# Feature-major residual and norms in a two-layer hybrid decoder trunk

## The edit

The residual lies with features on partitions, `h[128, 8, T]`, feature chunk c by position, and `x` and `y` are laid out so by the host, as are the weights, one contiguous piece each (`wts`). All projections but `v` write features by 512 positions, and a macro tile is worked in two halves (hf) of 512 positions. A norm (n is its number, 4 the final one) squares pairs of chunks on ScalarE (`sq`), adds them on VectorE (GpSimd for the next tile's input), sums over partitions by one f32 product with `mean1`, filled with 1/1024 (`ss`), takes Ln and Exp with scale -0.5 on ScalarE, and multiplies each of eight chunks by gain and root on VectorE (`xw`, or `fin` for the output). There are no transposes, no `junk`, no `ident`. A ring slot goes to the next piece when it is released. The input stage of layer 0 reads an own tile `xn0`. `alone` interleaves the second branch with the convolutions, and the convolutions of the first macro tile no longer wait for `wsT_in`.

```diff
+    def load(self, slot, old):
+        i = self.loaded
+        if i < len(PIECES):
+            self.loaded += 1
+            self.slot[i] = slot
+            self.add("w_in", i, piece=i, buf=slot, col=old)
     def release(self, i):
-        if i + NSLOT < len(PIECES):
-            self.add("w_in", i + NSLOT, piece=i + NSLOT)
+        self.load(self.slot[i], i)
+    def norm(self, n, mt, hf):
+        self.sums(n, mt, hf)
+        if n < 4:
+            self.rows(n, mt, hf)
+            return
+        for c in range(8):
+            self.add("fin", mt, hf, c, buf=(c // 2) % 3)
+            if c % 2 == 1 and mt + 1 < N_MT:
+                self.add("x_in", mt + 1, hf, c // 2)
+    def mlp(self, L, mt, first, side):
...
+            for hf in range(2):
+                for c in range(8):
+                    b = self.bank()
+                    self.add("w1", L, mt, fq, hf, c, bank=b, piece=wp[c // 4], buf=self.n_r % 3)
+                    self.n_r += 1
+                    n += 1
+                    if fq == 0 and n == 3:
+                        first()
...
+            for hf in range(2):
+                for d in range(8):
+                    self.add("w2", L, mt, fq, hf, d, bank=self.bank(), piece=p2[d // 4])
+                    n += 1
+                    if fq == 3:
+                        if d % 2 == 1:
+                            self.sq(2 if L == 0 else 4, mt, hf, d // 2)
+                        if hf == 1 and d == 2:
+                            self.norm(2 if L == 0 else 4, mt, 0)
...
+            self.out(mt, (lambda: self.norm(4, mt - 1, 1)) if mt else (lambda: None))
...
+            self.mlp(0, mt, lambda: self.norm(1, mt, 1), side)
...
         def tensor_program(pe):
+                if do == "ss":
...
+                        pe.wait_ge(summed.sem, summed["fold", n, mt, hf])
                     claim(b)
...
+                    pe.matmul(banks[b][:], lhsT=mean1[:], rhs=acc[:, 0, :], start=True, stop=True).then_inc(filled.sem, filled.done(k))
...
         def scalar_program(act):
+                    act.activation(out=dst, in_=part_, func=AF.Square).then_inc(squared.sem, squared.done(k))
+                elif do == "ss":
...
+                    act.wait_ge(filled.sem, filled[k])
+                    act.activation(out=rs[:, hf, :], in_=banks[b][:], func=AF.Ln, bias=eps[:, 0:1], scale=1.0).then_inc(rooted.sem, rooted.done(k + ("ln",)))
+                    act.wait_ge(rooted.sem, rooted[k + ("ln",)])
+                    act.activation(out=rs[:, hf, :], in_=rs[:, hf, :], func=AF.Exp, scale=-0.5).then_inc(rooted.sem, rooted.done(k))
...
-                            act.wait_ge(wsT_in.sem, wsT_in["wsT"])
...
         def vector_program(dve):
+                elif do == "sq":
...
+                    dve.tensor_tensor(out=acc[:], in0=acc[:], in1=sqt[pr % 2][:], op=ALU.add).then_inc(summed.sem, summed.done(k))
+                    if pr == 3:
+                        dve.wait_ge(summed.sem, summed[k])
+                        dve.tensor_tensor(out=acc[:, 0, :], in0=acc[:, 0, :], in1=acc[:, 1, :],
+                                          op=ALU.add).then_inc(summed.sem, summed.done(("fold", n, mt, hf)))
+                elif do == "xw":
...
+                    dve.scalar_tensor_tensor(out=dst[:, c, cols(hf)], in0=src, scalar=sm[:, SM_G + 8 * n + c:SM_G + 8 * n + c + 1],
+                                             in1=rs[:, hf, :], op0=ALU.mult, op1=ALU.mult).then_inc(normed.sem, normed.done(k))
```

More of the change, by code:

```diff
@@ L23 @@
 SM_G = 0
[L24 to L31, removed]
+SM_CB = 40
+SM_BU = 52
+SM_LNGV = 60
+SM_LNBV = 68
+SM_CAB = 76
+SM_LNG = 92
+SM_LNB = 108
+SM_N = 124
 class Signal:
@@ L115, in take, with sq, sums, rows @@
     def take(self, n):
-        self.pieces += n
-        return list(range(self.pieces - n, self.pieces))
-    def release(self, i):
-        if i + NSLOT < len(PIECES):
-            self.add("w_in", i + NSLOT, piece=i + NSLOT)
[L123 to L161, removed]
+        self.used += n
+        return list(range(self.used - n, self.used))
+    def load(self, slot, old):
[4 more added lines that the diff above has]
+            self.add("w_in", i, piece=i, buf=slot, col=old)
+    def release(self, i):
+        self.load(self.slot[i], i)
+    def sq(self, n, mt, hf, pr):
+        self.add("sq", n, mt, hf, pr)
+    def sums(self, n, mt, hf):
+        self.add("ss", n, mt, hf, bank=self.bank())
+    def rows(self, n, mt, hf):
+        for c in range(8):
+            self.add("xw", n, mt, hf, c)
+    def norm(self, n, mt, hf):
[8 more added lines that the diff above has]
+    def mlp(self, L, mt, first, side):
         for fq in range(4):
@@ L164, in mlp @@
             n = 0
[L165 to L178, removed]
@@ L192, in mlp @@
[L192 to L206, removed]
+            for hf in range(2):
+                for c in range(8):
+                    b = self.bank()
[4 more added lines that the diff above has]
+                        first()
+                    for go in side.get((fq, 0, n), ()):
+                        go()
+                    if hf == 1 and c % 4 == 3:
+                        self.release(wp[c // 4])
@@ new lines, in mlp @@
+            p2 = self.take(2)
+            n = 0
+            for hf in range(2):
[7 more added lines that the diff above has]
+                            self.norm(2 if L == 0 else 4, mt, 0)
+                    for go in side.get((fq, 1, n), ()):
+                        go()
+                    if hf == 1 and d % 4 == 3:
+                        self.release(p2[d // 4])
@@ L220, in glu @@
                 self.gated("glu", mt, m, hf, ps, pv)
-                if hf == 0:
-                    self.pop()
-                elif m % 2 == 1:
+                n += 1
+                if n == 2:
+                    behind()
+                if hf == 1 and m % 2 == 1:
                     self.add("to_x", mt, m // 2)
-            while self.pend and hf == 0:
-                self.pop()
         self.release(ps)
@@ L233, in free_in, with b_in, b_out @@
             self.release(p)
[L235 to L243, removed]
-    def b_branch(self, mt, m):
[L246 to L254, removed]
+    def b_in(self, mt, m):
+        self.add("c_halo", mt, m)
+        for hf in range(2):
+            self.gated("cv", mt, m, hf, self.pc, self.pbv)
+        self.add("c_halo_out", mt, m)
+        self.add("taps", mt, m)
+    def b_out(self, mt, m):
+        for hf in range(2):
+            self.add("bg", mt, m, hf, bank=self.bank(), piece=self.pbg)
+    def b_branch(self, mt, m):
+        self.b_in(mt, m)
+        self.b_out(mt, m)
     def conv(self, mt, m, pr):
@@ L275, in norm_silu, with out @@
             self.add("silu", mt, 4 * m + i)
-    def out(self, mt):
+    def out(self, mt, first):
         p2 = self.take(2)
-        cols = self.norm_cols()
+        n = 0
         bk = {}
         if mt == 0:
-            for tb in (4, 5, 6, 7, 0, 1, 2, 3):
-                for d in range(2):
+            for hf in (1, 0):
+                for d in range(8):
                     b = self.bank()
[L285 to L291, removed]
+                    if hf == 0:
+                        bk[d] = b
+                    self.add("out_b", mt, hf, d, bank=b, piece=p2[d // 4], buf="open" if hf == 0 else "add")
+        for hf in range(2):
+            for d in range(8):
                 if mt > 0:
-                    self.add("out", mt, tb, d, bank=self.bank(), piece=p2[d], buf="all")
-                elif tb < 4:
-                    self.add("out", mt, tb, d, bank=bk[tb, d], piece=p2[d], buf="rest")
-                else:
[L297 to L301, removed]
+                    self.add("out", mt, hf, d, bank=self.bank(), piece=p2[d // 4], buf="all")
+                elif hf == 0:
+                    self.add("out", mt, hf, d, bank=bk[d], piece=p2[d // 4], buf="rest")
+                else:
+                    self.add("out", mt, hf, d, bank=self.bank(), piece=p2[d // 4], buf="half")
+                n += 1
+                if n == 3:
+                    first()
+                if d % 2 == 1:
+                    self.sq(1, mt, hf, d // 2)
+                if hf == 1 and d == 2:
+                    self.norm(1, mt, 0)
+                if hf == 1 and d % 4 == 3:
+                    self.release(p2[d // 4])
     def alone(self, mt):
-        self.glu(mt)
+        self.glu(mt, lambda: self.norm(0, 0, 1))
         self.add("spatial_w")
@@ L317, in alone @@
             self.conv(mt, m, 1)
[L318 to L322, removed]
+        self.b_in(mt, 2)
+        self.ln_mm(mt, 2)
+        self.ln_mm(mt, 3)
         self.ln_var(mt)
-        self.add("taps", mt, 1)
-        self.add("ln_rstd", mt)
-        self.b_gates(mt, 1)
         self.norm_silu(mt, 0)
[L328 to L336, removed]
+        self.b_out(mt, 2)
+        self.norm_silu(mt, 1)
+        self.b_in(mt, 3)
+        self.norm_silu(mt, 2)
+        self.norm_silu(mt, 3)
```

(194 more changed lines are left out.)

659 lines of the change are left out of this document (270 added, 389 removed).

## The program it belongs to

```python
def rms_norm(x, g):
    y = x * lax.rsqrt(jnp.mean(x * x, axis=-1, keepdims=True) + RMS_EPS)
    return y * g

# layer 0: conv mixers
z = rms_norm(h, g0) @ w_in                  # 1024 -> 2560: a_val, a_gate, b_gate, c_gate, b_val
a = causal_depthwise_conv(a_val * sigmoid(a_gate), conv_a_w) + conv_a_b   # width 31
a = silu(layer_norm(a, ln_a_g, ln_a_b))
bo = b_gate * causal_depthwise_conv(c_gate * b_val, conv_b_w)             # width 3
h = h + concatenate([a, bo]) @ w_out
h = h + squared_relu_mlp(rms_norm(h, g1), w1[0], w2[0])
# layer 1: gated unit over chunks of 128 positions
u, v = split(gelu(rms_norm(h, g2) @ w_in1 + b_in))                        # 1024 -> 2 x 1024
sv = einsum("gts,bnsgc->bntgc", tril(w_s), layer_norm(v)) + b_s           # 8 groups
h = h + (u * sv) @ w_out1
h = h + squared_relu_mlp(rms_norm(h, g3), w1[1], w2[1])
y = rms_norm(h, final_norm_g)
```

## The kernel as it stood

| | us |
|---|---|
| median of 3 runs | 2801.23 (2800.58 to 2801.67) |
| the profiled execution | 2800.5, span of its slowest core 2799.0 |
| TensorE matmul busy | 2668.3 (95%) |
| VectorE, ScalarE, GpSimd busy | 1005.0, 923.6, 995.2 |
| `h` sums, VectorE L975, 128x512 | 691 ns each, 648 of them |
| transposed copy to `xnT`, VectorE L946, 128x1024 | 1218 ns each, 128 of them |
| squares for the norms, ScalarE L840, 128x1024 | 1053 ns each, 136 of them |
| transposes from `xnA`, TensorE L700 | 14.6 busy, 192 of them |
| idle of TensorE before L700, waits for `xn` | 25.4 |

### One profiled run, no edit

One profiled execution on the slowest core, in us unless ns is written; L12 is line 12 of the kernel. 1 busy time (PEld: TensorE's weight loads), 2 busy tenths in 40 slices (PEclk: granted clock), 3 DMA queues, 4 the chain that ended last, 5 costly groups with the idle time before them and its releaser, 6 DMA issues.

```text
span 2799.0 us, 39643 instructions; the slowest of 8 cores (2793.0 to 2799.0 us)
## 1 busy us (share of the span) xinstructions
PE 2668.3 (95%) x13424; PEld 1268.7 (45%) x13424; DVE 1005.0 (36%) x1549; ACT 923.6 (33%) x1524; POOL 995.2 (36%) x1217
## 2 busy tenths in 40 slices
PE   5669999999999999999999999999999999999998
PEld 3324444445544444444544444444454444444443
DVE  2353115552245123544253321454325421254123
ACT  3223236412234233632232413551223322264112
POOL 3114441413453433323343424341335334315423
PEclk9889999999999999999999999999999999999999
DMA  9554743565669674475767966546667875626653
GB/s 178 94 98 61 115 71 56 76 98 77 102 105 221 87 118 61 55 100 85 104 83 146 187 95 83 69 61 93 93 94 102 180 103 76 87 34 90 80 72 76
DMA packets 228068, 270.55 MB, mean 97 GB/s; under 512 B 20512, under 2 KB 210976, under 8 KB 225824
## 3 DMA queue, kind: packets, MB, share of 16 engines
q0 software_dynamic: 195744, 207.63, 55.2%
q1 hardware_dynamic: 32128, 60.39, 8.0%
HBM read 450.16 MB, written 17.04 MB: 167 GB/s over the span
## 4 chain that ended last, share of the span: by engine, by line
PE 86%; ACT 3%; issue 3%; DVE 3%; DMA 2%; POOL 1%; SPq 1%; DVEq 0%; ACTq 0%; POOLq 0%
PE bank L679 82%; PE bank L795 2%; PE bank L700 2%; DMA ring<-ev_w_in 1%; ACT arena L911 1%; SPq L1284 1%; DVE arena L1110 1%; ACT junk L919 1%; DMA arena<-convw 1%; ACT junk L840 1%; DVE arena L1007 1%; ACT arena L930 0%; PE bank L807 0%; SPq L1290 0%; POOL st L1233 0%
## 5 line engine op out<-in xcount | busy, mean ns | idle before, releaser
L679 PE MATMUL bank<-xnT,ring 128*128 128x512 bf16 x5888 | 1300.1, 381 | 22.7 <-DVE arena L1014 18.3
L679 PE MATMUL bank<-ring,arena 128*128 128x512 bf16 x5120 | 1133.1, 381 | 22.2 <-DVE arena L1014 15.3
L975 DVE TENSOR_TENSOR h<-bank,h 128x512 f32<-128x512 f32 x648 | 445.5, 691 | 1299.2 <-PE bank L679 1296.7
L679 PEld LDWEIGHTS bank<-xnT,ring 128*128 128x128 bf16 x5888 | 574.5, 98 | 713.3 <-issue 42.2
L679 PEld LDWEIGHTS bank<-ring,arena 128*128 128x128 bf16 x5120 | 498.9, 98 | 614.5 <-issue 36.1
L1228 POOL TENSOR_TENSOR arena<-arena 128x512 bf16<-128x512 f32 x512 | 551.4, 1082 | 318.7 <-ACT arena L905 317.4
L905 ACT ACTIVATE arena<-bank 128x512 f32<-128x512 f32 x512 | 304.6, 597 | 986.8 <-PE bank L679 956.1
L1149 POOL DMA_DIRECT2D ring<-w x128 | 117.3, 918 | 452.2 <-PE bank L679 450.9
L840 ACT ACTIVATE junk<-h 128x1024 bf16<-128x1024 f32 x136 | 143.2, 1053 | 209.1 <-DVE h L975 204.4
L946 DVE TENSOR_TENSOR xnT<-bank,sm 128x1024 bf16<-128x1024 bf16 x128 | 155.3, 1218 | 90.5 <-PE bank L700 74.4
L1167 POOL TENSOR_SCALAR st<-st 128x1 f32<-128x1 f32 x160 | 35.4, 221 | 380.5 <-ACT junk L840 378.6
(11 more groups left out here) (78 smaller groups left out, 1080.3 us busy)
## 6 DMA issues: line engine op xcount, KB each, us to landing
ring<-w POOLq DMA_DIRECT2D x128, 1024.0 KB, 13.5
ring<-ev_w_in POOLq DMA_DIRECT2D x18, 1024.0 KB, 17.3
arena<-convw POOLq DMA_DIRECT2D x16, 1152.0 KB, 11.5
h<-x SPq DMA_DIRECT2D x128, 128.0 KB, 5.6
ring<-od_w_in POOLq DMA_DIRECT2D x16, 1024.0 KB, 11.9
y<-arena SPq DMA_DIRECT2D x128, 128.0 KB, 3.9
arena<-x SPq DMA_DIRECT2D x96, 128.0 KB, 7.7
ring<-ev_w_out POOLq DMA_DIRECT2D x8, 1024.0 KB, 15.8
```

What stands on the lines that cost most here:

```text
L679: r = pe.matmul(banks[b][:], lhsT=lhs(kc), rhs=rhs(kc), start=start and kc == kcs[0], stop=stop and kc == kcs[-1])
L975: dve.tensor_tensor(out=h[:, tb, d * 512:(d + 1) * 512], in0=banks[b][:], in1=h[:, tb, d * 512:(d + 1) * 512], op=ALU.add).then_inc(hsum.s ...
```

## Measured

Change in run time: +6.7%.

The changed kernel takes 2982 to 2996 us against 2801.45 us before: ratio 1.0669, 95% interval 1.0628 to 1.0711. Only runs in which no die ran at a lower granted clock than the other are compared; two of the four of the changed kernel had such a die and are left out.

What follows compares the result with a forecast made beforehand. The prediction took TensorE, busy 95% of the span, as the bound. Its terms, -127 + 40 + 75 + 6, gave -6 us; settling slightly lower because the opening might give more, it forecast 2792 us, range 2735 to 2848.

Steps and rivals of the forecast that it cites:

- The direction: Whole kernel: slightly faster, 2792 us, with chances 0.52 faster, 0.10 within 0.2%, 0.38 slower.
- the price of the coarser norms: Stage seams: TensorE waits for norms ending per 512 positions in VectorE's program order, 5 us at each of 15, +75.
- 6 us at the end: End of the program: coarser pieces there too add 6 us.
- The opening: Program start: convolutions no longer wait for spatial weights, and weights come in contiguous runs; 25 us saved, perhaps more.
- Products for transposes: TensorE: 1,024 transposes removed, 60 us saved; 40 f32 products with ones added at 1.03 us each, about +40.
- The waits for the second branch: TensorE's waits behind L1014: half of 33.7 us expected to go, since the second branch is spread better.
- the seam from the first output projection into its MLP: Kernel before the change: TensorE was said never to pause across this seam, its transposes included.
- The way to the other side: Strongest case for slower: sums run at contended speeds and each seam costs 8 us, giving 2835 us; slower had chance 0.38.

## Review

### Why the prediction was wrong

**Main cause.** VectorE works residual sums, sums of squares and scalings of a half in one order, and in the changed kernel each sum of squares stands right behind the residual sum whose square it needs. VectorE waits there for ScalarE's square, 125 us in 92 waits outside the opening, and everything behind it comes late. TensorE waits 219 us at the products with ones (`mean1`), which need these sums, 168 us of it outside the opening. With the sums alone moved one pair later in VectorE's order, the 125 us became 8.5, TensorE's 168 us became 89, and the kernel took 2882 to 2885 us instead of 2982 to 2996. With the sums of squares taken off VectorE and GpSimd (bf16 squares, eight products) it took 2849 us, in one run; before the change 2801 us. So over half of the loss comes from the order on VectorE alone: it fell from 6.7% to 2.8%.

**The direction.** The forecast was 2792 us, slightly faster, from 127 us removed against 121 us added. The kernel became 6.7% slower, 181 to 194 us. The step that failed most is the price of the coarser norms: 75 us at 15 seams, and 6 us at the end, against 168 us measured in 26 waits. The opening, 44 us off, and the clock, some 35 us that were not in the sum (partly the same time), come next.

**The coarser norms, 5 us at 15 seams: mechanism right, size far off.** The prediction held that TensorE would wait because the scalings of the first half and the sums of the second stand in one VectorE order, some 12 us for eight scalings, five residual sums, three wide sums and a fold. That was too low already by its own rows: 8 x 0.75, 5 x 0.69, 3 x 1.28 and some 0.7 for the fold are 14 us, 8 of them behind the scalings. At the seam looked at, from 960.0 to 977.9 us, the chain took 17.9 us, 12.5 of them behind the scalings, and 4.4 us of these are VectorE's waits for the squares. The estimate had counted the operations in the chain, and not that VectorE would also sit idle inside it: with the sums one pair later the part behind the scalings took 8.4 us. And one wait was counted for each of 15 seams. The trace has 26 outside the opening, 168 us or 6.5 us each instead of 5, and half of that, 84 us, at three places: at every output seam between two macro tiles three waits in a row (18.7, 6.5 and 5.6 us at the first), since the final norm and the next one both pass there. Two stand at each seam behind the gated unit, 4 to 6 us each.

**The output stores were not seen.** With three buffers for four pairs, the fourth pair of scalings of the final norm waited 11.3 us for a store, in front of the residual sums. A fourth buffer alone gave 16 to 34 us; with the sums already off VectorE it gave nothing that can be told, and there VectorE's waits for loads of the next x rose from 19.6 to 63.0 us.

**The clock was left out.** A product with ones takes 1.02 us in a running stream and 2.04 us behind 24 of the 28 waits. From 930 to 935 us, about the product behind the wait of 18.7 us, the granted clock was 0.50, the lower level of 1.2 GHz; from 275 to 465 us, where TensorE never paused, it was 1.00, which is 2.4 GHz. The mean granted clock was 0.949 on the profiled core against 0.986, and the 11,520 matmuls of 128x512 in bf16, the same number before and after, were busy 2584.4 us instead of 2548.9, 35.5 us more. The f32 product itself is not what lowers it: the stretch from 275 to 465 us holds two of them without a wait. The Trainium skill (TensorE: Matmul & The Clock Gate, "HAM oscillation — how this bites in real kernels") tells of a kernel whose recurring gaps, there waits for loads, let the engine fall to half rate, so that each piece behind a gap starts cold; by that rule each wait costs more than its length, and this trace agrees with its 2.04 us.

**Products for transposes: right.** The transposes had been busy 79.1 us in all (64.5 + 14.6), the products are busy 66.8 us, 1.67 us each and not 1.03, because most run behind a wait. The exchange was near even and a little in favour, as forecast (60 us against 40). The waits for the second branch, of which half of 33.7 us was to go, fell to 11.5 us: that was right as well.

**The opening, forecast 25 us faster, became slower.** The first MLP's products began at 242.7 us instead of 224.0, 44 us off the forecast. The convolutions no longer wait for the spatial weights, but the product for the second half's norm stands two pairs into the first stage, and the last of its x is squared only at 64 us: TensorE waits 26.1 us there. The clock in the stretch from 105 to 231 us was 0.75 instead of 0.86. No run tried the opening by itself.

**A row read wrong.** The prediction took the stretch from 430 to 460 us, busy throughout, for the seam from the first output projection into its MLP. The trace has the end of the first MLP and the start of layer 1 there. At the first output projection TensorE had paused about 1 us before each of seven groups of transposes, from 206 to 227 us; at the second, from 877 to 903 us, it was busy throughout. No term of the sum hangs on it.

**The rival considered and dropped.** That the product merely stands too early in TensorE's order: moved later in the MLP, in layer 1 and in the input stage it gave 13 to 31 us, and in the MLP part of the wait reappeared at the scalings; the products behind the first two waits at each output seam, 68 of the 168 us, were not moved. And a product that reads a constant, so that TensorE doesn't wait for the sums at all, still took 2938 to 2946 us; the waits moved to scalings and to banks not emptied.

**The way to the other side.** The prediction's case for a slower kernel, 2835 us, had sums at contended speeds and 8 us at each seam. The direction came, and the cause was another: at the seam looked at the sums took 1.23 us each, less than the 1.28 reckoned with. What was too long was the waiting between them.

**What stays open.** With the sums off VectorE and four buffers 1.4% remain above the kernel before. The opening's waits and the loads of x at the output seams lie there; their shares were not tried one by one. Nor was the new layout of weights and x, or the new order of the ring, taken back alone.

### What to carry to other kernels

When a norm moves to coarser pieces, write down each engine's program order around the seam and add to the chain every in-order wait for another engine, not only the operations. A reduction that follows another engine's result belongs at least one piece behind it in the order; that alone gave 97 to 113 us here. And a wait on TensorE can cost more than its length: a product behind such a wait took 2.04 us instead of 1.02.

### What the hardware showed that was not expected

A wait of 4.09 us occurred ahead of several products with ones: the one at 578.75 us ran at half rate behind it (2.04 us), the one at 2726.66 us at nearly full rate (1.10 us). There the granted clock fell just behind the product, to 0.50 from 2728 to 2731 us. So the length of one product doesn't tell whether the wait before it cost the clock.

VectorE's scaling with two operands in SBUF took 747 ns in the opening, 803 ns on average at the seams and 1135 ns on average for the next tile's input, which runs beside GpSimd's squares of the MLP; the fold of 512 took 0.69 us at 931 us and 1.34 us at 976.5 us, when GpSimd was squaring. The Trainium skill (GPSIMD Engine Reference, "1. Specifications") states that GpSimd shares its SBUF interfaces with VectorE and contends with instructions that have two SBUF inputs; the trace agrees.

With contiguous pieces the median landing time of 1 MB fell to 8.7 us, from 13.5 us for the MLPs' pieces (11.9 to 17.3 for the others), and GpSimd's issue from 0.92 to 0.56 us. There was little for it to win on the path: TensorE had waited for pieces in the ring only 0.6 us in all before.
